# State-space parameters of a hybrid decoder step computed ahead for both halves, with their products placed between the input projection's tiles

**Profile.** The page is one execution under the profiler, slowest core; times in us unless marked ns, Lnnn a source line. Parts: engine busy times, 40 slices in busy tenths (PEclk is TensorE's granted clock), DMA queues, the critical chain, the costliest instruction groups (busy, mean ns, idle before and its releaser), DMA issues.

```text
span 2387.3 us, 29114 instructions
## 1 busy us (share of the span) xinstructions
PE 2048.8 (86%) x11318; PEld 1717.7 (72%) x11318; DVE 699.2 (29%) x1844; ACT 385.9 (16%) x783; POOL 244.7 (10%) x436
## 2 busy tenths in 40 slices
PE   7994547898999999999994556897999999999983
PEld 5784323687888888887784422686899999999982
DVE  2068776213100110002167777313200000000005
ACT  4111253102000000001201244103010001000012
POOL 0202341210000000000202341200100000000000
PEclk8896567799999999999996567797999999999995
DMA  3612211241122212221412210220456687777862
GB/s 123 177 41 29 56 51 34 82 163 51 61 72 81 70 63 71 77 82 36 105 50 27 53 51 23 89 80 23 144 171 229 226 285 260 252 273 280 273 235 75
DMA packets 77724, 275.94 MB, mean 116 GB/s; under 512 B 12948, under 2 KB 13684, under 8 KB 77408
## 3 DMA queue, kind: packets, MB, share of 16 engines
q1 hardware_dynamic: 56880, 216.40, 27.2%
q0 software_dynamic: 20720, 57.77, 9.1%
HBM read 246.57 MB, written 25.18 MB: 114 GB/s over the span
## 4 chain that ended last, share of the span: by engine, by line
PE 77%; DVE 11%; ACT 4%; issue 4%; DMA 2%; POOLq 1%; POOL 1%; DVEq 0%; ACTq 0%; SPq 0%
PE pair L582 41%; PE pair L952 22%; DVE phase L1308 3%; PE pair L604 2%; DVE phase L1307 2%; PE pair L819 1%; PE pair L736 1%; PE pair L746 1%; PE pair L656 1%; ACT x_res L1025 1%; PE pair L687 1%; DVE phase L1278 1%; ACT phase L1115 1%; POOLq L476 1%; PE pair L836 1%
## 5 line engine op out<-in xcount | busy, mean ns | idle before, releaser
L582 PE MATMUL pair<-x_res,ring 128*128 128x272 f32 (+2 forms) x2816 | 665.2, 398 | 24.3 <-ACT x_res L1022 12.2
L582 PEld LDWEIGHTS pair<-x_res,ring 128*128 128x128 f32 x2816 | 541.5, 193 | 144.9 <-issue 23.7
L952 PE MATMUL pair<-phase,ring 128*128 128x136 f32 (+5 forms) x4224 | 538.6, 290 | 9.0 <-issue 8.0
L952 PEld LDWEIGHTS pair<-phase,ring 128*128 128x128 f32 x4224 | 535.7, 190 | 11.1 <-issue 9.8
L582 PE MATMUL pair<-phase,ring 128*128 128x272 f32 x832 | 193.8, 393 | 2.4 <-DVE mark L1672 2.4
L582 PEld LDWEIGHTS pair<-phase,ring 128*128 128x128 f32 x832 | 157.9, 190 | 35.6 <-issue 3.2
L1698 DVE TENSOR_TENSOR phase<-sg,pair 128x136 f32<-128x136 f32 (+5 forms) x88 | 27.2, 310 | 361.7 <-ACT sg L1225 361.7
L582 PE MATMUL pair<-cat,ring 128*128 128x272 f32 x512 | 123.1, 405 | 1.8 <-ACT cat L1170 1.8
L582 PEld LDWEIGHTS pair<-cat,ring 128*128 128x128 f32 x512 | 100.6, 197 | 23.7 <-ACT cat L1170 2.1
L1669 DVE TENSOR_TENSOR phase<-sg,pair 128x544 f32<-128x544 f32 x22 | 15.9, 721 | 304.6 <-PE pair L582 304.6
L1225 ACT ACTIVATE sg<-pair 128x136 f32<-128x136 f32 (+5 forms) x88 | 25.9, 295 | 326.7 <-PE pair L952 326.7
(11 more groups left out here) (351 smaller groups left out, 1881.1 us busy)
## 6 DMA issues: line engine op xcount, KB each, us to landing
ring<-w_gu_t SPq DMA_DIRECT2D x220, 512.0 KB, 4.3
ring<-w_dn_t SPq DMA_DIRECT2D x80, 704.0 KB, 5.2
ring<-w_in_t SPq DMA_DIRECT2D x28, 512.0 KB, 4.3
ring<-w_ple_t SPq DMA_DIRECT2D x16, 640.0 KB, 3.9
ring<-w_out_t SPq DMA_DIRECT2D x16, 512.0 KB, 3.6
gathered_x<-phase POOLq DMA_DIRECT2D x9, 512.0 KB, 8.0
ring<-w_glu_t SPq DMA_DIRECT2D x16, 256.0 KB, 2.6
phase<-c_k POOLq DMA_DIRECT2D x64, 64.0 KB, 2.1
```

Source lines behind the costliest of these rows:

```text
L582: last = mm(pair[s][0:rows, 512 * half:512 * half + b - a], w(kc), rhs(kc)[:, a:b], start=(i == 0), stop=(i == len(kcs) - 1))
L952: last = mm(pair[s][:, 512 * j:512 * j + CAPS[e]], w[:, 128 * kc:128 * kc + 128], src[:, kc, :], start=(kc == 0), stop=(kc == kn_ - 1))
```

**Old kernel.**

| what | us |
|---|---|
| median of three runs | 2388.86 (2387.90 to 2391.69) |
| the profiled execution, its time | 2389.0 |
| its span in the trace | 2387.3 |
| layer 0, last tile's end to the attention's first matmul | 173.23 to 262.31 |
| layer 1, the same | 1254.08 to 1342.60 |
| dense channel mixer, first block's up tiles | 631.06 to 792.67 |

**Reference program.**

```
u, q, k, v, q_idx, k_idx, w_idx = split_columns(x @ w_in)
...
a_bar = jnp.exp(lam * dt)
b_bar = ((a_bar - 1.0) / lam)[:, :, None] * lax.complex(b_re, b_im)
bu = jnp.einsum('blgc,gnc->blgn', uf, b_bar)
bu = bu.at[:, 0].add(a_bar * h0)
_, h = lax.associative_scan(combine, (a_seq, bu), axis=1)
y = jnp.einsum('blgn,gcn->blgc', h, c).real + d_skip * uf
```

**Change tried.**

- Both halves of a layer get parameter buffers of their own (`sm`, `P`, `Bb`, `CP`, `E`, `BT`, `toep` become pairs); the second half's lie partly in the memory of `rbias`, `cat` and `sg`. Since `rbias` is overwritten, its table is loaded from DRAM in both layers, after the last g.
- DVE's parameter code becomes a generator `prep(l, hf)` of five stages: angles; powers and the factor of B; B and BP; CP; E. In layer 0 the first two stages of half 0 run before the first layer norm, and the rest of both halves at the start of the projection. For layer 1, half 0 is prepared in the first dense block of layer 0: a stage behind each of the up steps 2 to 6 on DVE, bt behind down tile 1 and kd behind down tile 5 on PE, and the Toeplitz DMAs behind them on POOL.
- `front_plan` places the S5 products between the projection's tiles. All tiles use pairs 0 and 1 (m % 2); tables, bt, kd, g and y use pairs 2 and 3. PE, ACT and POOL follow the same plan.
- SP loads the lower half of u's S5 layout (four rows, eight DMAs) ahead of the weights of tile 9; POOL loads the upper half. POOL loads both halves' parameters at the very start. ACT, no longer DVE, copies the sample bias `bs`. The two dense blocks are written out and no longer looped.

```diff
+        def front_plan(l):
+            steps = [("job", m) for m in range(WIN_T)]
+            put = {4: ["bt1"], 5: ["kd1"], 6: ["g0"], 9: ["y0"], 10: ["g1"], 13: ["y1"]}
+            if l == 0:
+                put.update({0: ["tab0"], 1: ["tab1", "tabs"], 2: ["bt0"], 3: ["kd0"]})
...
+                singles[6:6] = [("kd", 0), ("kd", 1)]
+                singles[2:2] = [("bt", 0), ("bt", 1)]
...
+                    if m == 9:
+                        sp.wait_ge(u_zero, 2 * l + 2)
+                        sp.wait_ge(u_out, 16 * (l + 1))
+                        for r in range(CH // 2):
+                            u_rows(sp, r, u_in_low)
...
+            for hf in range(2):
+                pool.dma_start(par_flat[hf], io["ssm_t"][0, hf]).then_inc(par_in[hf], 16)
             pool.wait_ge(x_in[KC - 3], 16)
...
+                for r in range(CH // 2, CH):
+                    u_rows(pool, r, u_in)
+                if l == 0:
+                    pool.wait_ge(kd_ready, 1)
+                    shift(0, 1)
+                pool.wait_ge(kd_ready, l + 2)
+                shift(1, l + 1)
...
+                        pool.wait_ge(g_mm, 2 * (v + 1))
+                        pool.wait_ge(toep_in[1], 128 * (l + 1))
+                        pool.wait_ge(f_out, 32)
+                        pool.dma_start(rbias[:, :, :], bass.AP(fdram, 127, ...)).then_inc(rbias_in, 16)
...
-                    job(n + m, m % 4, 128, range(KC), xr, split=256 if m < 4 else T // 2, norm=2 * l if m == 0 else None)
+                        job(n + m, m % 2, 128, range(KC), xr, split=256 if m < 4 else T // 2, norm=2 * l if m == 0 else None)
...
+                    elif kind == "kd":
+                        pe.wait_ge(bt_ready, l + m + 1)
+                        pe.wait_ge(cp_ready, v)
+                        for a in range(2):
+                            last = taps(m, a, pair[2 + a])
+                        last.then_inc(kd_mm, 1)
...
+                    if kind == "bt":
+                        act.wait_ge(bt_mm, l + m + 1)
+                        if m:
+                            act.wait_ge(toep_in[0], 128 * (l + 1))
+                        for k in range(2):
+                            ins = A(BT[m][:, k].rearrange("p e n -> p (e n)"), pair[2 + k][:, :], ACT.Copy)
...
+            ahead = prep(0, 0)
+            next(ahead)
+            next(ahead)
             layer_norm(0)
...
+                other = prep(l, 1)
+                next(other)
+                next(other)
+                if l == 0:
+                    dve.wait_ge(consts_in, 80)
+                    dve.wait_ge(rel_in, 32)
+                    V.tensor_tensor(reltk, reltk, cst[:, C_MT:C_MT + 128], ALU.mult).then_inc(tk_ready, 1)
+                    for _ in range(3):
+                        next(ahead)
+                for _ in range(3):
+                    next(other)
                 for hf in range(2):
-                    v = 2 * l + hf + 1
...
+                    scan(l, hf)
```

More of the change, by code:

```diff
@@ new lines, in build @@
+        toep0 = blocks_of(late(HG * 128))
+        par_flat = [late(HP * PAR_F) for _ in range(2)]
+        Bb0 = states(late(2 * HP * GC))
+        P0 = late(2 * (CH + 1) * HP).rearrange("p (k m e) -> p k m e", k=2, e=HP)
+        sm0 = late(24 * HP).rearrange("p (n e) -> p n e", e=HP)
+        set1_at = late.at
+        CP1 = powers_of(late(2 * HP * (CH + 1) * GC))
+        P1 = early(2 * (CH + 1) * HP).rearrange("p (k m e) -> p k m e", k=2, e=HP)
+        sm1 = early(24 * HP).rearrange("p (n e) -> p n e", e=HP)
@@ L653, in _ @@
-                for tt in range(NQT + 1):
-                    rows = 128 if tt < NQT else NS
-                    for kc in range(KC):
-                        last = mm(pair[2][0:rows, VW_AT[tt]:VW_AT[tt] + 136], x[:, kc, 128 * tt:128 * tt + rows], wv(kc),
-                                  start=(kc == 0), stop=(kc == KC - 1))
-                        if tt == 0 and kc == 0:
-                            last.then_inc(jobs_begun, 1)
-                for kc in range(KC):
-                    last = mm(pair[2][0:NH, WS_AT:WS_AT + NS], wv(kc)[:, 128:136], x[:, kc, SEQ:T],
-                              start=(kc == 0), stop=(kc == KC - 1))
@@ L982, in _ @@
                         pe.wait_ge(gb_ready, NE)
-                        dense_blocks(n + BLOCK_JOBS * NE, NE, 2)
+                        c0 = list(c.n)
+                        with pe.Fori(0, NE) as e:
+                            dense_block(n + BLOCK_JOBS * NE, e, c0, 2 * FT, False)
+                        for s in range(4):
+                            c.n[s] += FFN_USES[s] * NE
                 layer_norm(2 + 2 * l)
@@ L1045, in _ @@
                 dst += [kn[:, :], kin[:, :]]
[L1046 to L1060 removed]
+                step_exp(l, 1)
@@ L1247, in _ @@
                             A(gb[:, e, :], pair[2 + e % 2][:, 0:T], ACT.Copy).then_inc(gb_ready, 1)
-                        dense_blocks(NE)
+                        c0 = list(c.n)
+                        with act.Fori(0, NE) as e:
+                            dense_block(e, c0, False)
+                        for s in range(4):
+                            c.n[s] += FFN_USES[s] * NE
                 layer_norm(2 + 2 * l)
@@ L1721, in _ @@
                         dve.wait_ge(gb_ready, NE)
-                        dense_blocks(NE)
+                        c0 = list(c.n)
+                        with dve.Fori(0, NE) as e:
+                            dense_block(e, c0, sums_done[0], None)
+                        for s in range(4):
+                            c.n[s] += FFN_USES[s] * NE
+                        sums_done[0] += (KC - 1) * NE
                 if l == L - 1:
```

761 lines of the change are left out of this document (429 added, 332 removed).

**Outcome.** Run time went down by 3.9%.

| | median us | runs |
|---|---|---|
| before | 2388.85 | 2387.90 to 2391.69 (4) |
| changed | 2295.85 | 2291.97 to 2299.75 (4) |

The ratio is 0.9609, 95% interval 0.9591 to 0.9627: 93 us faster. The forecast was 2274, its range 2263 to 2300; so the time lies in the range, but some 20 us of the expected gain are missing. The profiled execution took 2291.97 us, its span 2290.3 (before 2389.0 and 2387.3).

A forecast was written before the change was run, and what follows sets the result against it. PE was taken as the bound, waiting in one stretch per layer between the last projection tile and the attention. From 2389.0 us, layer 0 -57.7, layer 1 -62.5 and dense mixer +5.6 gave -114.6: 2274.4 us, range 2263 to 2300.

The forecast's parts named there:

- the step with 28 us on it: S5 products y between full tiles: twice the profiled clock, 7.1 us a half; at the lower clock 28.4 us more in all.
- part 3: Layer 0's projection: DVE's parameter stages and scans finish in time, bt1 with 5.5 us to spare, kd1 with 3.1.
- The feared wait for `cp_ready`: Sign that the forecast is wrong: PE waiting for DVE's CP stage, due 3.1 us ahead of kd1 in layer 0.
- Part 1: PE time left between projection tiles: 14.9 us a half, kd 3.67 of it; layer 0 -57.5 us, layer 1 -62.5.
- Part 4: POOL's u store, u loads and Toeplitz DMAs in layer 0: kd1 waits +2.3 us, bounds 0 and 8.8 more.
- Part 2: Dense mixer: layer 1's half 0 bt and kd add 5.6 us on full PE; DVE's stages there cost nothing.
- Part 5: Start and tables: parameter loads beside x cost +1.7 us, tables and first tiles gain 4.2; tile 2 starts at 70.6.
- The tables: Layer 0's start: second four at 1.07 us (-3.3), no 0.88 us wait for the sample bias; -4.2, between -6 and 0.
- (a): Rival: hand-offs to PE come late ahead of kd1, g or y; 2311 us with one layer, 2348 with both; 12%.
- (b): Rival: projection tiles lose the clock, 8.0 us more each; gain gone at 14 of 30 tiles, 2568 at worst; 2%.
- (c): Rival: gain lost at the attention's entry, bias table or last y store over 25 us late; about 2300 to 2389; 1%.
- (d): Rival: better than summed, faster clock at the attention, tables save 6, kd1 doesn't wait; some 10 us, 2264 and below; 3%.

The follow-up runs named there:

- e1_alternate: Changed kernel with kd's 32 products alternating between the two partition halves again, as before the change, not 16 from each half in a row: 2279.63 us, ratio 0.9548.
- e6_both: Changed kernel with kd's products alternating between partition halves and layer 0's half 0 taps in memory of their own: 2269.73 us, ratio 0.9498.
- the kernel with the 2.43 us wait: Changed kernel with layer 0's eight Toeplitz DMAs of half 0 ahead of POOL's eight u loads on its queue: 2289.69 us, ratio 0.9578.

**Why the prediction came out as it did.**

**The frame was right, the sum short.** The bound (two stretches in which PE waits) and its price held: layer 1 gave 58.6 of the 62.5 us, and some 3.1 of the missing 3.9 are kd's order. y at the full clock, the step with 28 us on it, was right: forecast 7.1 us a half, measured 7.25. So was the way from the last tile to the attention: 1.7 forecast, 1.5 and 1.6 measured.

**DVE kept up** (part 3). Its marks of BP and CP of half 1, forecast for 94.5 and 106.2:

```profile
95.00 0.06 DVE L1514 MEMSET mark<- 128x1 f32 x1
106.73 0.06 DVE L1519 MEMSET mark<- 128x1 f32 x1
```

Stages that ran beside full tiles before ran at the same durations here. The feared wait for `cp_ready` didn't come, in the faster kernels either, where kd1 began at 110.38.

**Part 1's row was right, its use wrong.** kd's 3.67 us is the price of products in alternating order. The changed `taps` writes them half by half, which the code shows and the counts in the order of instructions don't: 32 matmuls in both. The term was 3.67 four times and measured 6.74, 12.96, 6.74 and 6.74; 3.07 in each place is the order's, as e1_alternate and e6_both show, and the rest of the 12.96 the clock's.

**Part 4 was the mis-sized term.** Its timetable held up to the issue: u's first load back at 96.19 (95.7 forecast), the Toeplitz DMAs from 101.19 (100.9). Their landing took 15.7 us from the first issue, not 8.8; the bound of twice 8.8 holds it, though the range took only 6.5 of those 8.8 more. But the row behind 8.8 stood in the chain behind the tiles, with little else moving, and part 4 asked of SP's u loads only what they hold up on SP's own queue, not what they share with others; that small rows on SP's queue were in no row of before, it said itself. And it priced a wait at its length. The wait of 6.1 us cost 6.3 more in kd1 and 2.3 in the next tile, for the clock: a rise in price that no bound contained. Layer 0's account: kd0 3.1, the wait 3.8 over the forecast 2.3, kd1 9.3, the next tile 2.3, tables 0.5, together 19.0 of the 19.2 us that are missing.

**Part 2** had the same error of kd's order: +8.1 in place of +5.6. DVE's stages were hidden: in a window of 162 us over the up steps PE was busy for 161.57, and for 161.60 before.

**Part 5**: the first full chain of tiles begins 1.70 us later, as forecast (1.7). The tables gave 3.7 of 4.2: the second four ran at the full clock, but tile 1 between the two groups took 9.25 us.

```profile
43.07 6.70 PE L660 MATMUL pair<-x_res,ring 128*128 128x256 f32 x18 [0.23 <-ACT x_res L1134]
...
54.24 9.25 PE L660 MATMUL pair<-x_res,ring 128*128 128x256 f32 x32
```

**The rivals.** Of (a), the hand-offs, one of ten came late, the one for which part 4 had counted a wait. (b) didn't happen. The tiles on two pairs kept the clock, as in the stretch of g0's end and three tiles ahead of y0:

```profile
142.00:166.00 24.00, 24.00 (x155) 20.16 (x150) 14.00 (x42) 1.52 (x4) 0.58 (x1) 1.00 0.22 71
```

The rule on cycling through PSUM banks (the Trainium skill, "TensorE: Matmul & The Clock Gate", section "A second HAM failure mode: psum-queue depth-cycling") tells of short pauses; in that window PE was busy for all of the 24.00 us, so the change of pairs made no pause and the rule wasn't put to the test. What did bring the clock down is a plain wait. (c) didn't happen: both reloads of the bias table landed in 8.8 us, the first by 192, 30 us before it was wanted. Of (d) a part came, as gains outside the sum: layer 1's norm 2.8 us and the attentions 1.6 and 4.5, 8.9 together. They hid about a third of the 25.6 us that the summed terms fell short (19.2, 2.5 and 3.9). Without them the time would have been 2300.9 (profiled execution) to 2304.8 (median), just above the range: that it lies inside is in part luck. That the clock carried over is what the windows of layer 1 show (0.94 for 0.72 in the norm, 0.65 for 0.50 in the attention's first 20 us); in layer 0's attention it hardly rose (0.52 for 0.50), and what gave the 1.6 us there is open. No run separated it.

**What to carry to other kernels.**

Where PE waits for a chain of small steps, computing some of them ahead gained nothing here by itself: the gain is in work that stands in the waits. Price a moved product by a row with the same order of issue, and price a wait on PE by its length plus the slower products behind it. Ask of a DMA not only what stands ahead of it on its own queue, but what the other queues have under way. When a buffer is reused, look for who now waits for its last reader: moving the small array elsewhere was worth as much as making its DMAs faster.

**What the runs showed of the hardware.**

- 32 products on 64 partitions: 3.67 us when the halves of the partitions alternate, 6.74 when 16 of one half come in a row, both at granted clock 1.00. The output alternates between two PSUM pairs with the halves, so the two aren't told apart.
- A wait of PE of 6.10 us and one of 2.43 us were each followed by a whole kd at 0.50 (12.96 and 12.89 us); one of 0.97 us was not. Filling the 6 us with useless products was faster than waiting. In the kernel with the 2.43 us wait one of five runs took 2281.11 us where the others took 2288.44 to 2291.08; whether the clock held in that run is open, as only one run has a trace.
- The same eight u loads were some 3,700 packets from SP's queue and a few hundred at most from POOL's, yet the DMA engines were nearly as busy with them (106% and 96% in 20 us, at some 130 GB/s). DMAs of 16 to 128 KB on POOL's queue took 9.5 to 11.9 us beside u loads of both queues that were issued ahead of them, 8.5 to 9.3 behind sixteen of POOL alone, and 3.1 to 5.4 ahead of those.
